# Uneven last projection pieces, and idle TensorE products between the last weight tiles of a one-layer kernel

## The chip, the cores and the metric

The kernel runs on all 8 cores of one Trainium2 chip, each core on 32 of the 256 tokens. The time is device microseconds of the slowest core. The kernel before takes 552.92 us (median of 3 runs, 552.77 to 553.12). Cores 0 to 3 are die 0 and cores 4 to 7 are die 1.

## The reference, cut to what matters

One layer: mixers and their output projection, a PEER expert layer, and then the per-layer input embedding. Only the last two lines of the layer matter for this change:

```
h = h + peer_ffn(rms_norm(h, norm_ffn[i]), ...)                    # 32 gathered experts per head and token
gate = jax.nn.sigmoid(rms_norm(h, norm_ple[i]) @ ple_gate[i])      # (256, 2048) @ (2048, 2048)
h = h + gate * (p[i] @ ple_proj[i])                                # (256, 256) @ (256, 2048)
```

All is float32. D_MODEL is 2048, PLE_DIM is 256.

## The kernel before, in words

**Layout.** A core keeps its 32 tokens by 2048 columns as a tile of 128 partitions by 512 columns: four blocks of 32 partitions, and block b holds columns 512b to 512b+511. `project` (L926) multiplies one tile of weights, 128 rows by 2048 columns (1 MB), in four products of 32 output partitions and 512 columns. They stand side by side in the array, so that the profile shows the four starting together, in two passes each, as 8 records per tile.

**Weights.** SyncE (SP) issues one DMA per tile in the order of the list `TILES`, into a ring of 10 slots or into areas beside it that have come free (`BESIDE`, `AREA`). The last tiles of the list (`LATE`) are gate tiles 8 to 15 and the two pieces of the second projection tile, `("proj", 1)` and `("proj", 2)`. They go into areas that the expert loop has left: SP waits for `v_used` to reach `LATE_FROM` (30), issues gate 8 to 15 one after another, waits for `v_used` 31, and issues the two proj pieces (L376). The source of a piece is a half of the rows of `w_proj[1]`, which the host has laid out so that each half of the columns of the four blocks lies together.

**The end of the program, engine by engine.** TensorE runs the 32 steps of the expert loop (L1236). Ahead of the last step it computes proj tile 0 in two halves (`project_half`, L1215: 256 columns in each of the four blocks, half 0 into bank 0 and half 1 into bank 5), then 5 idle products (`keep_awake(WARM)`, L1221: the 128x128 identity by itself into bank 6, which nobody reads). Two more calls of `keep_awake`, of 3 and 2 products, stand around the transposes of h. Then come the 16 gate tiles, accumulated in bank 3, and the two proj pieces, which add the second half of the contraction to banks 0 and 5. Each tile is waited for by its own semaphore, directly ahead of its products.

ScalarE waits for the last gate tile and then computes the sigmoid in two halves of 256 columns (L605). VectorE waits, for each half, for the proj piece and for the sigmoid, and then multiplies (L908) and adds h (L909). SP waits for each half's `out_ready` and stores that half (L390), 128 KB each, and at last waits for both stores. So the end of the program is this chain per half: gate tile 15, proj piece, multiply, add, store.

```
            for k in range(KC):
                project(tile("gate", k), OWNT[:, chunk(k), :], 3, k == 0, k == KC - 1).then_inc(tile_used, 1)
            for j in range(2):
                project_half(tile("proj", 1 + j), 1, j).then_inc(tile_used, 1)
```

TensorE takes its instructions in order: a product that stands ahead of a tile's wait is done before the tile is looked for.

Of the kernel before, what the change touches and what calls it, by code (L numbers as in the profile page):

```python
# [29 lines left out]
ALU = mybir.AluOpType  # L30
ACT = mybir.ActivationFunctionType
# [3 lines left out]
P = 128  # L35
# [3 lines left out]
B4 = P // Q  # L39
D = 2048  # L40
# [29 lines left out]
SLOTS = 5  # L70
LATE_FROM = 30
WARM = 5
NTAB = T + Q + T + Q
TAB_K, TAB_Q, TAB_IK, TAB_IQ = 0, T, T + Q, 2 * T + Q

# [53 lines left out]
def layer_kernel(nc, d, out):  # L129
# [64 lines left out]
    areas = [cut(ytreg, j * D, D) for j in range(2)] + [cut(stage, 2 * D, D)] + [cut(later, j * D, D) for j in (0, 1, 2, 3, 4, 5, 0, 1, 2)]  # L194
    areas += [cut(ytreg, j * D, D) for j in range(2)]
    freed = [PICKED[pick_slot(LATE_FROM - 3 + j // 2)][:, j % 2 * D:(j % 2 + 1) * D] for j in range(len(LATE) - 3)]
    areas += freed[:-1] + [freed[-1][:, j * D // 2:(j + 1) * D // 2] for j in range(2)]
    AREA = dict(zip(BESIDE, areas))

    YT = cut(ytreg, 0, KC, T)  # L200
# [50 lines left out]
    CAND2 = cut(work, 4352, PK * PK)  # L251
    OH = cut(work, 4608, 2 * PK, PK)
    SIG = cut(work, 0, BW)
    HALF = (slice(0, BW // 2), slice(BW // 2, BW))

    RSTDQ, SSQ, RSTDX, SSX = (SMALL[:, j:j + w] for j, w in ((0, 1), (1, 1), (2, 2), (4, 2)))
    KSCALE = cut(SMALL, 52, NH // 4, 8)
# [73 lines left out]
    def blocks(bank, b, width=BW):  # L331

        return ps[bank][Q * b:Q * (b + 1), 0:width]
# [7 lines left out]
    with ctx, nc.Block() as block:  # L341

        @block.sync
        def _(sp):
# [11 lines left out]
            for kind, k in TILES:  # L356
                if (kind, k) == ("out", 12):
                    sp.wait_ge(s_mm, 2)
                    load("gainf", GAINF, d["gainf"])
                for name, dst in late.get((kind, k), ()):  # L360
                    load(name, dst, d[name])
                if (kind, k) == IN_YT[0]:
                    sp.wait_ge(tile_used, used(("v", 7)))
                if (kind, k) == IN_STAGE[0]:
                    sp.wait_ge(score_mm, 1)
                if (kind, k) == IN_LATER[0]:
                    sp.wait_ge(part_used, PARTS * len(SPLIT))
                if (kind, k) == IN_FREED[0]:
                    sp.wait_ge(tile_used, used(("v", 15)))
                if (kind, k) == LATE[0]:  # L370
                    sp.wait_ge(v_used, LATE_FROM)
                if (kind, k) == LATE[-2]:
                    sp.wait_ge(v_used, LATE_FROM + 1)
                if (kind, k) in BESIDE:
                    src = d["w_proj"][1][:, (k - 1) * D // 2:k * D // 2] if kind == "proj" else d["w_" + kind][k]
                    sp.dma_start(AREA[kind, k], src).then_inc(beside_loaded[kind, k], 16)  # L376
                    continue
                n = RING_POS[kind, k]
                if n >= RING:

                    before = IN_RING[n - RING]
                    if before[0] in ("k", "ki"):
                        turn = TURN[INDEX_KEYS if before[0] == "ki" else before[1]]
                        sp.wait_ge(lo_ready, PARTS * (turn + 1))
                    else:
                        sp.wait_ge(tile_used, used(before))
                sp.dma_start(ring[:, n % RING, 0:width.get(kind, D)], d["w_" + kind][k]).then_inc(tile_loaded[n % RING], 16)  # L387
            for j in range(2):
                sp.wait_ge(out_ready, j + 1)
                sp.dma_start(out[:, HALF[j]], HN[:, HALF[j]]).then_inc(out_stored, 16)  # L390
            sp.wait_ge(out_stored, 32)

        @block.gpsimd
# [51 lines left out]
        def _(act):  # L445
# [156 lines left out]
            act.wait_ge(tile_used, used(("gate", KC - 1)))  # L602
            act.wait_ge(rstdh_ready, 2)
            for j in range(2):
                nc.scalar.activation(SIG[:, HALF[j]], ps[3][:, HALF[j]], ACT.Sigmoid, scale=RSTDH[:, 1:2]).then_inc(sig_ready, 1)  # L605

        @block.vector
        def _(dve):
            own = [0]

            def seq(ins):

                own[0] += 1
                ins.then_inc(dve_own, 1)
                dve.wait_ge(dve_own, own[0])
# [289 lines left out]
            for j in range(2):  # L905
                dve.wait_ge(tile_used, used(("proj", j + 1)))
                dve.wait_ge(sig_ready, j + 1)
                seq(nc.vector.tensor_tensor(SIG[:, HALF[j]], SIG[:, HALF[j]], ps[PROJBANK[j]][:, 0:BW // 2], ALU.mult))  # L908
                nc.vector.tensor_tensor(HN[:, HALF[j]], H[:, HALF[j]], SIG[:, HALF[j]], ALU.add).then_inc(out_ready, 1)  # L909

        @block.tensor
        def _(pe):
# [16 lines left out]
            def chunk(k):  # L929

                return 4 * (k % 4) + k // 4
# [278 lines left out]

            pe.wait_ge(sall_ready, 1)

            def project_half(w, k, j):
                for b in range(B4):
                    ins = mm(blocks(PROJBANK[j], b, BW // 2), PLET[:, k, :], w[:, BW // 2 * b:BW // 2 * (b + 1)], start=k == 0, stop=k == 1)  # L1215
                return ins

            def keep_awake(n):
# [5 lines left out]
            for g in range(PICKS):  # L1224
                if g == PICKS - 1:
                    first = tile("proj", 0)
                    project_half(first[:, 0:D // 2], 0, 0)
                    project_half(first[:, D // 2:D], 0, 1).then_inc(tile_used, 1)
                    keep_awake(WARM)
                if g < PICKS - 1:  # L1230
                    pe.wait_ge(picked[pick_slot(g)], 16 * (g // SLOTS + 1))
# [14 lines left out]
            keep_awake(2)  # L1246
            pe.wait_ge(h3t_ready, 1)
            for k in range(KC):
                project(tile("gate", k), OWNT[:, chunk(k), :], 3, k == 0, k == KC - 1).then_inc(tile_used, 1)

            for j in range(2):
                project_half(tile("proj", 1 + j), 1, j).then_inc(tile_used, 1)


def constants(core, gains):
# [88 lines left out]
```

## Time and profile before

| | us |
|---|---|
| Median of 3 runs | 552.92 |
| Profiled execution, its own time | 552.22 |
| Span of its slowest core (core 3) | 550.7 |
| Spans of the 8 cores | 548.4 to 550.7 |

The span runs from the first to the last instruction of a core. The profiled execution's own time is 1.52 us longer than the span of its slowest core. TensorE is busy for 61% of the span, the DMA engines move 331 GB/s over all of it, and the chain that ended last consists of DMA for 53% and of TensorE for 27%. In the timeline a row gives start, duration, engine, line, operation, and in brackets the idle time before it and what ended it. Matmul ends are modelled, so that the pace of a stage is better read from the starts.

### The profile page before, as it was taken

To read this page: it belongs to the slowest core of one execution; us is meant where nothing else is said; L and a number is where in the kernel's file an instruction comes from. 1 tells how busy PE (TensorE), PEld (TensorE's weight loads), DVE (VectorE), ACT (ScalarE), POOL (GpSimd) and SP (SyncE) were. 2 spreads that over 40 slices of the span, in tenths; PEclk is the share of its full clock that TensorE was granted. 3 is DMA by queue.
4 is the path that set the end of the run, shared out by engine and by line. 5 is a ranking of instruction groups with operands and counts; after the bars stand their busy time and mean duration, and the time that the engine had idled before them with its cause. 6 is when DMAs were issued, how large, how long until landed. Compare 5 with 4: busy or idle time off the path is not lost.

```text
span 550.7 us, 7230 instructions; the slowest of 8 cores (548.4 to 550.7 us)
## 1 busy us (share of the span) xinstructions
PE 335.1 (61%) x2640; PEld 195.1 (35%) x2640; DVE 194.4 (35%) x341; ACT 92.5 (17%) x218; POOL 150.3 (27%) x118
## 2 busy tenths in 40 slices
PE   4789999889999989766655003322332233222694
PEld 3577777776998948402102000000000000000230
DVE  2700521641654841000000764344334433444401
ACT  4423225332323311100011001000000000000010
POOL 2674656912446510000000123131221211311000
PEclk9999899999999999956565555555555555555697
DMA  8999999999999999999999999999999999999994
GB/s 241 336 335 342 335 342 323 320 333 346 342 332 340 338 341 336 343 335 340 345 337 326 339 328 345 343 343 339 349 339 350 340 339 348 346 336 339 324 343 161
DMA packets 21604, 182.53 MB, mean 331 GB/s; under 512 B 2545, under 2 KB 3089, under 8 KB 3649
## 3 DMA queue, kind: packets, MB, share of 16 engines
q1 hardware_dynamic: 16818, 114.96, 62.1%
q0 software_dynamic: 4752, 67.11, 35.5%
q8 instruction: 22, 0.36, 0.3%
q14 instruction: 12, 0.10, 0.1%
HBM read 181.80 MB, written 0.26 MB: 331 GB/s over the span
## 4 chain that ended last, share of the span: by engine, by line
DMA 53%; PE 27%; DVE 6%; SPq 5%; issue 4%; POOL 2%; ACT 2%; DVEq 0%; ACTq 0%; POOLq 0%
DMA stage<-in_uv,expert_index 28%; DMA ring<-in_w_query 6%; DMA ring<-in_w_out 6%; DMA ring<-in_w_k 5%; DMA stage<-in_w_gate 5%; PE bank L997 4%; PE bank L993 4%; PE bank L994 4%; SPq L387 3%; PE bank L926 3%; PE bank L1050 3%; DVE stage L890 3%; PE bank L1236 2%; DMA stage<-in_xtok 2%; SPq L376 2%
## 5 line engine op out<-in xcount | busy, mean ns | idle before, releaser
L1236 PE MATMUL bank<-later,work 128*32 128x512 f32 x160 | 37.8, 1034 | 106.7 <-DVE work L893 106.1
L419 POOL TENSOR_TENSOR w_lo<-ring,w_hi 128x512 fp32r<-128x512 f32 x64 | 86.9, 1385 | 51.9 <-ACT w_hi L454 51.5
L398 POOL DMA_INDIRECT later<-in_uv,expert_index x19 | 31.4, 1651 | 148.2 <-PE bank L1236 82.5
L926 PE MATMUL bank<-ring,own_t 128*32 128x512 f32 x384 | 58.3, 723 | 22.0 <-DMA ring<-in_w_query 13.0
L993 PE MATMUL bank<-x_hi,w_hi 128*128 128x256 f32 x256 | 66.7, 292 | 3.2 <-ACT w_hi L454 3.2
L890 DVE SCALAR_TENSOR_TENSOR later<-later,work 128x2048 f32<-128x2048 f32 x20 | 45.8, 2292 | 57.9 <-DMA later<-in_uv,expert_index 57.9
L994 PE MATMUL bank<-x_lo,w_hi 128*128 128x256 f32 x256 | 65.0, 286 | 0.0
L1236 PE MATMUL bank<-stage,work 128*32 128x512 f32 x96 | 23.2, 1057 | 50.1 <-DVE work L893 50.1
L1236 PEld LDWEIGHTS bank<-later,work 128*32 128x32 f32 x160 | 4.5, 138 | 137.8 <-issue 137.8
L993 PEld LDWEIGHTS bank<-x_hi,w_hi 128*128 128x128 f32 x256 | 49.7, 194 | 6.9 <-issue 6.7
L454 ACT ACTIVATE w_hi<-ring 128x512 fp32r<-128x512 f32 (+1 forms) x68 | 38.4, 610 | 80.7 <-DMA ring<-in_w_k 51.2
L994 PEld LDWEIGHTS bank<-x_lo,w_hi 128*128 128x128 f32 x256 | 49.8, 194 | 0.0
L997 PE MATMUL bank<-x_hi,w_lo 128*128 128x256 f32 x256 | 42.2, 287 | 2.8 <-POOL w_lo L419 2.8
L890 DVE SCALAR_TENSOR_TENSOR stage<-stage,work 128x2048 f32<-128x2048 f32 x12 | 27.5, 2294 | 37.7 <-DMA stage<-in_uv,expert_index 37.7
L997 PEld LDWEIGHTS bank<-x_hi,w_lo 128*128 128x128 f32 x256 | 35.6, 194 | 3.7 <-issue 3.5
L598 ACT ACTIVATE admissible<-admissible 128x1 f32<-128x1 f32 x32 | 6.5, 203 | 179.4 <-DVE later L890 108.5
L403 POOL TENSOR_TENSOR small<-small,const 128x8 f32<-128x8 f32 (+3 forms) x9 | 10.1, 1124 | 95.6 <-DVE small L618 85.9
L926 PEld LDWEIGHTS bank<-ring,own_t 128*32 128x32 f32 x384 | 11.9, 120 | 57.0 <-issue 55.7
L1050 PE MATMUL bank<-work,stage 128*128 128x256 f32 x128 | 30.0, 386 | 2.0 <-ACT work L482 1.9
L1236 PEld LDWEIGHTS bank<-stage,work 128*32 128x32 f32 x96 | 2.8, 140 | 70.5 <-issue 70.5
L1050 PEld LDWEIGHTS bank<-work,stage 128*128 128x128 f32 x128 | 23.6, 190 | 8.4 <-issue 5.6
L398 POOL DMA_INDIRECT stage<-in_uv,expert_index x12 | 11.2, 936 | 48.2 <-PE bank L1236 47.6
(203 smaller groups left out, 350.3 us busy)
## 6 DMA issues: line engine op xcount, KB each, us to landing
ring<-in_w_k SPq DMA_DIRECT2D x16, 1024.0 KB, 24.7
ring<-in_w_q SPq DMA_DIRECT2D x16, 1024.0 KB, 24.6
ring<-in_w_query SPq DMA_DIRECT2D x13, 1024.0 KB, 32.7
ring<-in_w_v SPq DMA_DIRECT2D x12, 1024.0 KB, 20.4
ring<-in_w_out SPq DMA_DIRECT2D x11, 1024.0 KB, 25.1
ring<-in_w_idx SPq DMA_DIRECT2D x8, 1040.0 KB, 27.5
ring<-in_w_gate SPq DMA_DIRECT2D x8, 1024.0 KB, 34.2
stage<-in_w_gate SPq DMA_DIRECT2D x4, 1024.0 KB, 22.4
```

The costliest lines, as they stand in the source:

```text
L376: sp.dma_start(AREA[kind, k], src).then_inc(beside_loaded[kind, k], 16)
L387: sp.dma_start(ring[:, n % RING, 0:width.get(kind, D)], d["w_" + kind][k]).then_inc(tile_loaded[n % RING], 16)
L398: nc.gpsimd.indirect_dma_start(PICKED[pick_slot(n)], None, d["uv"], bass.IndirectOffsetOnAxis(ap=IDX[:, n:n + 1], axis=0)).then_inc(picked ...
L419: nc.gpsimd.tensor_tensor(low, w, high.bitcast(F32), ALU.subtract).then_inc(lo_ready, 1)
L454: nc.scalar.activation(high, w, ACT.Copy).then_inc(hi_ready, 1)
L890: nc.vector.scalar_tensor_tensor(out=row, in0=row, scalar=1.0, in1=HN2R, op0=ALU.mult, op1=ALU.mult, accum_out=COEF[:, 0, g:g + 1]).then_i ...
L926: ins = mm(blocks(bank, b), lhsT, w[:, BW * b:BW * (b + 1)], start=first, stop=last)
L993: mm(dst, WH[:, u, c], XH[:, k, :], start=k == 0, stop=False)
L994: mm(dst, WH[:, u, c], XL[:, k, :], start=False, stop=False)
L997: ins = mm(dst, WL[:, u, c], XH[:, k, :], start=False, stop=k == KC - 1)
L1050: ins = mm(ps[YBANK[m][pr % 3]][:, e * T:(e + 1) * T], XTOK[:, kt, P * c:P * (c + 1)], PT[:, kt, m, :], start=kt == 0, stop=kt == TT - 1)
L1236: ins = mm(blocks(PEERBANK, b), DG[:, g, :], PICKED[pick_slot(g)][:, D + BW * b:D + BW * (b + 1)], start=g == 0, stop=g == PICKS - 1)
```

## The change

The pieces of the last proj tile have 384 and 128 columns per block in place of 256 and 256. That holds for the DMAs of the pieces (768 KB and 256 KB), their areas and their host layout, for the TensorE products of proj tiles 0 and 1, and for the sigmoids, the multiplies, the adds and the two stores (192 KB and 64 KB). Further, idle products are added: 4 ahead of gate tile 14, 7 ahead of gate tile 15, 3 ahead of the first proj piece and 1 ahead of the second. Every one stands ahead of the wait for the tile's DMA.

```diff
+AWAKE = {KC - 2: 4, KC - 1: 7}
+CUT = (0, 3 * BW // 4, BW)
...
-    areas += freed[:-1] + [freed[-1][:, j * D // 2:(j + 1) * D // 2] for j in range(2)]
+    areas += freed[:-1] + [freed[-1][:, B4 * CUT[j]:B4 * CUT[j + 1]] for j in range(2)]
...
-    HALF = (slice(0, BW // 2), slice(BW // 2, BW))
+    PIECE = tuple(slice(a, b) for a, b in zip(CUT, CUT[1:]))
...
-                    src = d["w_proj"][1][:, (k - 1) * D // 2:k * D // 2] if kind == "proj" else d["w_" + kind][k]
+                    src = d["w_proj"][1][:, B4 * CUT[k - 1]:B4 * CUT[k]] if kind == "proj" else d["w_" + kind][k]
...
-                sp.dma_start(out[:, HALF[j]], HN[:, HALF[j]]).then_inc(out_stored, 16)
+                sp.dma_start(out[:, PIECE[j]], HN[:, PIECE[j]]).then_inc(out_stored, 16)
...
-                nc.scalar.activation(SIG[:, HALF[j]], ps[3][:, HALF[j]], ACT.Sigmoid, scale=RSTDH[:, 1:2]).then_inc(sig_ready, 1)
+                nc.scalar.activation(SIG[:, PIECE[j]], ps[3][:, PIECE[j]], ACT.Sigmoid, scale=RSTDH[:, 1:2]).then_inc(sig_ready, 1)
...
-                seq(nc.vector.tensor_tensor(SIG[:, HALF[j]], SIG[:, HALF[j]], ps[PROJBANK[j]][:, 0:BW // 2], ALU.mult))
-                nc.vector.tensor_tensor(HN[:, HALF[j]], H[:, HALF[j]], SIG[:, HALF[j]], ALU.add).then_inc(out_ready, 1)
+                seq(nc.vector.tensor_tensor(SIG[:, PIECE[j]], SIG[:, PIECE[j]], ps[PROJBANK[j]][:, 0:CUT[j + 1] - CUT[j]], ALU.mult))
+                nc.vector.tensor_tensor(HN[:, PIECE[j]], H[:, PIECE[j]], SIG[:, PIECE[j]], ALU.add).then_inc(out_ready, 1)
...
-            def project_half(w, k, j):
+            def project_piece(w, k, j):
+                n = CUT[j + 1] - CUT[j]
                 for b in range(B4):
-                    ins = mm(blocks(PROJBANK[j], b, BW // 2), PLET[:, k, :], w[:, BW // 2 * b:BW // 2 * (b + 1)], start=k == 0, stop=k == 1)
+                    ins = mm(blocks(PROJBANK[j], b, n), PLET[:, k, :], w[:, n * b:n * (b + 1)], start=k == 0, stop=k == 1)
                 return ins
...
-                    project_half(first[:, 0:D // 2], 0, 0)
-                    project_half(first[:, D // 2:D], 0, 1).then_inc(tile_used, 1)
+                    project_piece(first[:, 0:B4 * CUT[1]], 0, 0)
+                    project_piece(first[:, B4 * CUT[1]:D], 0, 1).then_inc(tile_used, 1)
...
             for k in range(KC):
+                keep_awake(AWAKE.get(k, 0))
                 project(tile("gate", k), OWNT[:, chunk(k), :], 3, k == 0, k == KC - 1).then_inc(tile_used, 1)
 
             for j in range(2):
-                project_half(tile("proj", 1 + j), 1, j).then_inc(tile_used, 1)
+                keep_awake(3 - 2 * j)
+                project_piece(tile("proj", 1 + j), 1, j).then_inc(tile_used, 1)
```

## Rows read from the trace of the kernel before

**Rows 1.** Spans and granted TensorE clock, by core: two of the eight cores.

```profile
core 0: 550.0 us, clock 0.741
...
core 6: 550.2 us, clock 0.721
```

**Rows 2.** The chain that ended last, core 3: start, duration, what.

```profile
516.74 26.91 DMA stage<-in_w_gate
```

**Rows 3.** Timeline of core 3 from gate tile 10 to the end.

```profile
534.21 2.33 PE L926 MATMUL bank<-later,own_t 128*32 128x512 f32 x16
...
536.31 2.33 PE L926 MATMUL bank<-stage,own_t 128*32 128x512 f32 x16
...
539.90 1.26 PE L926 MATMUL bank<-stage,own_t 128*32 128x512 f32 x8 [1.26 <-DMA stage<-in_w_gate]
...
543.78 1.93 PE L926 MATMUL bank<-stage,own_t 128*32 128x512 f32 x8 [2.62 <-DMA stage<-in_w_gate]
...
545.46 1.83 PE L1215 MATMUL bank<-later,ple_t 128*32 128x256 f32 x16
...
545.89 0.84 ACT L605 ACTIVATE work<-bank,small 128x256 f32<-128x256 f32 x2 [20.53 <-PE bank L926]
...
546.77 0.42 DVE L908 TENSOR_TENSOR work<-work,bank 128x256 f32<-128x256 f32 x1 [22.10 <-ACT work L605]
547.29 0.42 DVE L909 TENSOR_TENSOR hn<-h,work 128x256 f32<-128x256 f32 x1
547.63 0.41 DVE L908 TENSOR_TENSOR work<-work,bank 128x256 f32<-128x256 f32 x1
547.79 1.20 SPq L390 DMA_DIRECT2D out<-hn  x2
548.15 0.42 DVE L909 TENSOR_TENSOR hn<-h,work 128x256 f32<-128x256 f32 x1
```

**Rows 4.** Core 3 by stretches: busy times, then granted clock, DMA share, GB/s.

```profile
540.00:543.00 3.00, 1.16 (x8) 0.07 (x7) 0.00 (x0) 0.00 (x0) 0.00 (x0) 0.81 0.78 270
...
544.00:546.00 2.00, 2.00 (x16) 0.40 (x8) 0.00 (x0) 0.11 (x1) 0.00 (x0) 0.50 0.07 29
...
547.00:550.00 3.00, 0.29 (x4) 0.00 (x0) 1.37 (x4) 0.00 (x0) 0.00 (x0) 0.81 0.25 87
```

**Rows 5.** Timeline of core 6, then of core 0: gate tiles 14 and 15.

```profile
540.79 1.26 PE L926 MATMUL bank<-stage,own_t 128*32 128x512 f32 x8 [1.97 <-DMA stage<-in_w_gate]
543.30 1.94 PE L926 MATMUL bank<-stage,own_t 128*32 128x512 f32 x8 [1.25 <-DMA stage<-in_w_gate]
...
540.40 1.93 PE L926 MATMUL bank<-stage,own_t 128*32 128x512 f32 x8 [1.96 <-DMA stage<-in_w_gate]
543.14 1.93 PE L926 MATMUL bank<-stage,own_t 128*32 128x512 f32 x8 [0.81 <-DMA stage<-in_w_gate]
```

**Rows 6.** Timeline of core 3 at clock 1.00: last expert step, idle products, add.

```profile
521.15 1.06 PE L1236 MATMUL bank<-later,work 128*32 128x512 f32 x8 [0.58 <-DMA later<-in_uv,expert_index]
522.14 0.94 PE L1221 MATMUL bank<-const 128*128 128x128 f32 x6
522.34 0.69 DVE L897 TENSOR_TENSOR h<-h,bank 128x512 f32<-128x512 f32 x1 [4.07 <-PE bank L1236]
```

**Rows 7.** One line's instructions, core 3: ns min/median/max, first and last start.

```profile
L1221 PE MATMUL bank<-const x20: 275/275/583, 518.8 to 524.6; 128*128 128x128 f32 x20
...
L1206 PE MATMUL bank<-subkeys,work x8: 421/421/553, 298.9 to 300.6; 128*128 128x128 f32 x8
```

**Rows 8.** Core 3 by stretches, around L1206.

```profile
298.00:301.00 3.00, 2.13 (x9) 1.78 (x8) 0.00 (x0) 0.60 (x1) 0.00 (x0) 0.50 1.01 355
```

**Rows 9.** The DMAs of the two proj pieces, core 3: issue, time to landing.

```profile
L376 SPq DMA_DIRECT2D later<-in_w_proj x2: 328/437/546, 518.0 to 518.4; - x2
...
DMA to landing us min/median/max: 26.9/27.4/27.8
```

**Rows 10.** Core 3 by stretches, the first of the two stores.

```profile
548.50:549.50 1.00, 0.00 (x0) 0.00 (x0) 0.07 (x1) 0.00 (x0) 0.00 (x0) 0.81 0.39 136
```

More of the change, by code:

```diff
@@ L1309 @@
     gains = np.concatenate([norm_mix.reshape(KC, P).T, gple, qk_a.T, qk_b.T], axis=1)
+    proj = np.asarray(ple_proj)[0].reshape(2, P, B4, BW)
     shared = {
@@ L1321 @@
         "w_query": c(np.asarray(peer_query)[0].reshape(KC, P, D)),
-        "w_proj": c(np.asarray(ple_proj)[0].reshape(2, P, B4, 2, BW // 2).transpose(0, 1, 3, 2, 4).reshape(2, P, D)),
+        "w_proj": np.concatenate([proj[..., a:b].reshape(2, P, -1) for a, b in zip(CUT, CUT[1:])], axis=2),
         "w_gate": c(np.asarray(ple_gate)[0].reshape(KC, P, D)),
```

## The prediction

> **What bounds the kernel now.** I read the spans by core first: core 3 ends last, 550.7 us after its start, and cores 0 and 6 end 0.7 and 0.5 us earlier [rows 1]. The reader is to see that the slowest core is one of several near ties, so that anything which delays another core by more than half a microsecond makes that one the slowest. Then I read the end of the chain of waits. It hangs for 26.91 us on one transfer, the DMA of gate tile 15, until 543.65, and everything behind it is the tail that this change touches [rows 2]. The timeline gives the tail of core 3 in full [rows 3]: tile 15 starts at 543.78, the first proj piece at 545.46, so the tile takes 1.68; the first multiply starts at 546.77, the last add ends at 548.57, and the span ends 2.13 later with the second store. The sigmoid starts at 545.89 and its first half is done in about half of 0.84, at 546.3, so the first multiply waits for the proj piece and not for the sigmoid.
>
> The stretches tell why tile 15 takes 1.68 [rows 4]. From 540 to 543 TensorE was busy for 1.16 of 3 us and kept 0.81 of its clock; from 544 to 546 it was granted 0.50, the 1.2 GHz level. At 0.81 two tiles take 2.10 (starts at 534.21 and 536.31 [rows 3]), 1.05 each. So the tail runs slowed down after an idle wait, and on core 0 tile 14 is slow too, by its modelled 1.93 against 1.26 on core 6 [rows 5].
>
> The last view is the spacing of the last two tiles, as the new products stand between them: 3.88 us on core 3 [rows 3], 2.74 on core 0 and 2.51 on core 6 [rows 5].
>
> **The change, part by part.**
>
> *Price of an idle product.* One product is two records. At full clock six of them fill 0.94 with a last record of 0.275 [rows 6, 7], so the pace is (0.94 - 0.275)/5 = 0.133 per record and 0.27 per product. At clock 0.50 eight records of the same shape start over 1.7 us [rows 7, 8], 0.24 per record and 0.48 per product; these have changing weights, so that 0.48 is an upper value. No row shows the shape at 0.81. By a straight line in 1/clock it is 0.133 + 0.107 x 0.235 = 0.158 per record, 0.31 per product (bounds 0.27 and 0.48).
>
> *Four products ahead of tile 14.* On core 3 tile 13 streams until 536.31 + 2.10 = 538.41 and tile 14 starts at 539.90 [rows 3]. 4 x 0.31 = 1.25 ends at 539.66. The DMA wait hides them, with 0.2 us to spare. Later loads do not wait for tile 14's products, since the last issues stand at 518.0 to 518.4 [rows 9], so a small delay would matter only through the next step.
>
> *Seven products ahead of tile 15.* Tile 14 and the products take 1.05 + 7 x 0.31 = 3.24 us from tile 14's start. Tile 15 can start at the later of that and its landing. Core 3: 539.90 + 3.24 = 543.14, before 543.78: hidden. Core 6: 540.79 + 3.24 = 544.03 against 543.30: 0.73 late. Core 0: 540.40 + 3.24 = 543.64 against 543.14: 0.50 late. The bounds: with 0.27 per product tile 15 is 0.45 late on core 6, with 0.48 per product and a slow tile 14 (1.68 + 3.36 = 5.04) it is 2.5 late.
>
> The Trainium skill, "TensorE: Matmul & The Clock Gate", section "Part 2: What happens when you issue a matmul", says that TensorE may fetch the next weights while a product is still streaming, so that a run of products is paced by its columns alone. By the rows at full clock a record costs 0.133, some 0.03 more than a quarter of what four times its columns cost, and that gives the 0.31 and the sum below; by the rule a product at 0.81 costs 0.26 and the sum is the first rival's 552.8. I keep the rows of these very products.
>
> *Tile 15 and the first proj piece, from the start of tile 15 to the first multiply.* Before: 1.68 + 0.86 (256 columns at 0.50, half of 1.68 less rounding) + 0.45 until VectorE starts = 2.99, as 546.77 - 543.78 [rows 3]. After, at clock 0.81: tile 15 1.05; three products 3 x 0.31 = 0.94, now on the path; 384 columns 0.75 x 1.05 = 0.79; and the way to VectorE. At full clock that is 0.34, since the last expert step starts at 521.15, streams 0.86 and lets the add start at 522.34 [rows 6] (0.86 is half of 1.68 within rounding); between 0.34 and 0.45 I take 0.38. Sum 3.16, that is 0.17 more than before. The faster clock gives back 0.63 on tile 15, and the three products and the wider piece take it again. The bounds are the two clocks: at 1.00 it is 0.86 + 0.80 + 0.64 + 0.34 = 2.64 (0.35 less than before), at 0.50 it is 1.68 + 1.44 + 1.29 + 0.45 = 4.86 (1.87 more). I take 0.81, as the rows grant it before the idle wait and again from 547 on [rows 4].
>
> *Landing of the first piece.* The two DMAs are issued at 518.0 and 518.4 and land 26.9 and 27.8 later [rows 9]. The first is the one at 26.9, 544.9, as its products start at 545.46; the second lands at 546.2. In between the DMA engines are busy for only 0.07 [rows 4], so that one of the sixteen is still working off its share. 256 KB more in the first piece are half of the second: I place its landing at 545.55, within 544.9 and 546.2. TensorE gets there at 543.78 + 1.05 + 0.94 = 545.77. So it is hidden, but by 0.2 us, and the three products are its cover.
>
> *The second piece.* One product and 128 columns take 0.31 + 0.26 behind the first piece's columns, plus 0.38: 0.95. VectorE is ready for it 0.38 + 0.655 + 0.475 = 1.51 behind them (below). Hidden by 0.56.
>
> *Sigmoid and VectorE.* The first sigmoid is ready some 2.0 after tile 15's start (1.05, then 0.4 to ScalarE as before, then 0.42 for 256 columns and 0.14 for 128 more), where the piece is ready at 3.16: hidden. VectorE needs 0.42 for 256 columns [rows 3] and 0.69 for 512 [rows 6], so 0.135 per 128. Before, the four starts are 0.52, 0.34 and 0.52 apart and the last lasts 0.42: 1.80. After: 0.655 + 0.475 + 0.385 + 0.285 = 1.80. No change.
>
> *The stores.* Only the last is on the path. The first store of 128 KB keeps the DMA engines busy for 0.39 [rows 10]; 64 KB would take half, and I count 0.15 less (bounds 0.20 less and, if the 192 KB store of 0.58 is still on the engines, 0.10 more: it is issued only 0.59 ahead of the second where it was 0.86).
>
> The Trainium skill, "DMA: Bandwidth & Descriptors", section "Anatomy of one DMA — SWDGE (gpsimd) path", puts most of a small transfer's time into the receipt of the last write and little into its size. The span that ends 2.13 behind the last add for 0.39 of transfer bears it out. By the rule alone a smaller last store gives next to nothing and the sum is 553.3; by the rows it gives the 0.15.
>
> *Proj tile 0, and the issues.* The same columns in other pieces, ahead of a wait for the last expert rows that leaves TensorE idle for 0.58 [rows 6]. SP's issues keep count and place, only sizes change; POOL's queue is untouched. Nothing.
>
> **The sum.** Core 3: 550.7 + 0 + 0.17 - 0.15 = 550.72. Core 6: 550.2 + 0.73 + 0.02 = 550.95. Core 0: 550.0 + 0.50 + 0.02 = 550.52. The slowest core becomes core 6, 0.25 later than core 3 was. The profiled execution took 552.22, 1.52 more than its span: 550.95 + 1.52 = 552.47 against 552.22. The median of the runs is 552.92, 0.70 above that execution, and the same 0.25 puts it at 553.2.
>
> **The rivals.**
>
> *The products or the clock are better: 552.6.* If a product is paced by its columns alone, it costs at 0.81 a quarter of a tile's 1.05, 0.26. Then tile 15 on core 6 starts at 540.79 + 1.05 + 1.84 = 543.68, 0.38 late, the way from there to the multiply takes 3.01, and with the store core 6 ends at 550.2 + 0.38 + 0.02 - 0.15 = 550.45 and core 3 at 550.57: 552.8. If the clock is 1.00, it is better still. At full clock tile 15 on core 6 starts at 540.79 + 0.86 + 1.86 = 543.51, 0.21 late, and then saves 0.35 and 0.15: 549.9. Core 3 waits for the piece until about 545.6, then 0.64 + 0.34: multiply at 546.6, 0.2 less, and 0.15: 550.35. That is 0.35 less than 550.7, so 552.6. For it: the full clock stood from 521 on. Against: 0.81 was the level before and after the idle wait [rows 4].
>
> *The landing takes the place: 553.6.* If the larger first piece lands with the last straggler, at 546.2, the first multiply of core 3 starts at 546.3 + 0.79 + 0.38 = 547.47, 0.70 later than before; less 0.15 that is +0.55, and 553.5, or 553.7 where the straggler is later by 0.2. For it: the late landings above. Against: the straggler's share of the added bytes is only half of the piece. It decides from a landing later than 545.8.
>
> *The products do not hold the clock: 556.2, slower.* Then they cost at 0.50 what they were to save. On core 0 the clock is low at tile 14 already: 540.40 + 1.68 + 7 x 0.48 = 545.44, 2.30 late; the rest takes 4.86 in place of 2.99, less 0.15: 550.0 + 2.30 + 1.87 - 0.15 = 554.0, 3.3 above 550.7. That is 556.2. If it falls only behind the products, the 1.87 alone gives 550.7 + 1.87 - 0.15 = 552.4, thus 554.6. It decides at the start of tile 15: granted 0.50 there is this case. For it: light load ran at a low clock on core 0 [rows 5]. Against: with the products TensorE is busy for nearly the whole of the wait in which it was busy for 1.16 of 3 us [rows 4].
>
> **How the numbers follow.** A measurement of this kernel can tell some 0.2%, 1.1 us, from no change. Forecast 0.54 (its own range 552.8 to 553.7), the better prices 0.24, landing 0.12, clock not held 0.07; 0.03 is left for a gain from elsewhere, as other landings of the same DMAs. The range 552.2 to 554.0 holds the first three with the bounds of the product's price, and leaves out most of the last two. Below 551.8 lies only the rest and a tail of the second: faster 0.05. Above 554.0 lie the clock not held and a tail of the landing: slower 0.08. Within: 0.87.
>
> **What would show it.** Right: granted clock 0.81 at tile 15 and at the proj pieces; tile 15 starting without a DMA wait, about 3.2 us after tile 14, on the cores whose last tiles land close together; the first multiply about 3.2 behind tile 15's start; the four VectorE steps 1.80 in all. Wrong: clock 0.50 or 1.00 there, products paced other than 0.31, a DMA wait ahead of the 384-column piece, or a time below 552.4, which would mean that the 0.63 on tile 15 is kept and the products cost next to nothing.

## The result: 554.16 us, slower by 0.24%

The changed kernel takes 554.16 us (median of 8 runs, 553.12 to 555.07), the kernel before 552.87 beside it. The ratio is 1.0024, with a 95% interval of 1.0014 to 1.0034. The forecast was 553.2, +0.25 us; measured is +1.29. The range ended at 554.0.

The profiled execution took 553.63, its spans are 549.8 to 552.1, and the slowest core is core 4 where it was core 3. In some executions of either kernel, above all on other chips, pairs of cores have a mean granted clock near 0.70 and take 5 to 8 us longer; where the experiments below speak of undisturbed cores, these are left out.

Spans and granted clock of two cores, changed kernel (as rows 1):

```profile
core 0: 551.9 us, clock 0.749
...
core 4: 552.1 us, clock 0.752
```

The chain that ended last, changed kernel, core 4 (start, duration, what; as rows 2):

```profile
517.79 23.66 DMA stage<-in_w_gate
541.46 0.14 issue
541.59 1.26 PE bank L928 x8
542.85 2.08 PE bank L1224 x14
544.94 1.19 PE bank L928 x8
546.12 1.02 PE bank L1224 x6
547.15 0.97 PE bank L1218 x8
```

The chain no longer hangs on the landing of gate tile 15. It hangs on that of tile 14, at 541.46, and from there on TensorE is never free: tile 14, seven idle products (14 records of L1224), tile 15, three idle products, the first piece. Some 3.1 us of the chain are idle products.

The timeline of the same core, changed kernel (as rows 3):

```profile
541.59 1.26 PE L928 MATMUL bank<-stage,own_t 128*32 128x512 f32 x8 [1.19 <-DMA stage<-in_w_gate]
...
542.78 2.15 PE L1224 MATMUL bank<-const 128*128 128x128 f32 x14
...
544.87 1.26 PE L928 MATMUL bank<-stage,own_t 128*32 128x512 f32 x8
...
546.05 1.09 PE L1224 MATMUL bank<-const 128*128 128x128 f32 x6
...
547.08 1.00 PE L1218 MATMUL bank<-later,ple_t 128*32 128x384 f32 x8
...
548.28 0.55 DVE L910 TENSOR_TENSOR work<-work,bank 128x384 f32<-128x384 f32 x1 [23.54 <-PE bank L1218]
...
548.94 0.56 DVE L911 TENSOR_TENSOR hn<-h,work 128x384 f32<-128x384 f32 x1
549.42 0.28 DVE L910 TENSOR_TENSOR work<-work,bank 128x128 f32<-128x128 f32 x1
549.80 0.29 DVE L911 TENSOR_TENSOR hn<-h,work 128x128 f32<-128x128 f32 x1
```

The row of tile 15 at 544.87 has no bracket: it waited for no DMA. The issue of its DMA, with the time to landing, on the same core:

```profile
L378 SPq DMA_DIRECT2D stage<-in_w_gate x1: 435/435/435, 518.3 to 518.3; - x1
...
DMA to landing us min/median/max: 25.6/25.6/25.6
```

It had landed at 518.3 + 25.6 = 543.9. The products held it for 0.97, where tile 15 started 0.13 behind its landing before (543.78 behind 543.65 [rows 2, 3]). The clock did what the change wants of it. By stretches, same core (busy times, granted clock, DMA share, GB/s; as rows 4):

```profile
541.00:544.00 3.00, 2.41 (x17) 1.41 (x18) 0.00 (x0) 0.00 (x0) 0.00 (x0) 0.81 0.68 268
544.00:547.00 3.00, 3.00 (x22) 1.76 (x20) 0.00 (x0) 0.69 (x2) 0.00 (x0) 0.81 0.09 37
```

It was 0.50 there before [rows 4]. All eight cores of the changed kernel show tile 15 with a modelled 1.26; before, all eight showed 1.85 to 1.94.

**A measure that the DMAs do not blur.** The landing of tile 15 scatters by microseconds between cores and executions. I therefore read, on each core of a profile, the time from the landing of tile 15 (issue plus time to landing) to the end of the core's span, and call it the tail. Before, it is 7.0 or 7.1 on all eight cores, mean 7.04. In the changed kernel it is 7.2 to 8.2, mean 7.72. Of the 0.7 that the mean tail grew, 0.35 is tile 15 held behind its landing (0.48 on the mean, 0.13 before), 0.44 is the way from its start to the first multiply (3.41 against 2.97), and 0.08 less comes behind that.

The 1.4 us between the two profiled slowest cores divide like this: tile 15 landed at 543.65 before and 543.9 after, 0.3; from landing to tile 15 it took 0.13 and now 0.97, 0.8; from there to the end it took 6.9 and now 7.2, 0.3. But that is one core. Core 0 ended at 551.9, only 0.2 earlier, and was hardly held: its tile 15 landed at 544.5 and started 0.2 later. Timeline, changed kernel, core 0:

```profile
544.71 1.26 PE L928 MATMUL bank<-stage,own_t 128*32 128x512 f32 x8
```

Without the hold core 0 would have been the slowest, so the hold made this execution some 0.2 us longer, and not 0.8. The other 1.2 is on core 0 a landing 0.9 later than that of core 3 before, and 0.3 behind it.

### The profile page after: what moved, and what is told of

It reads as the page before. It is cut to its first block, busy times and chain, and to the rows that moved or that the text cites. A ratio compares the mean times of both kernels' runs of the same rounds, so it can differ in the third digit from the quotient of the medians.

```text
span 552.1 us, 7290 instructions; the slowest of 8 cores (549.8 to 552.1 us)
## 1 busy us (share of the span) xinstructions
PE 335.6 (61%) x2670; PEld 197.1 (36%) x2670; DVE 192.7 (35%) x341; ACT 92.8 (17%) x218; POOL 146.2 (26%) x118
## 4 chain that ended last, share of the span: by engine, by line
DMA 51%; PE 28%; SPq 6%; DVE 6%; issue 4%; POOL 2%; ACT 2%; DVEq 0%; POOLq 0%; ACTq 0%
DMA stage<-in_uv,expert_index 28%; DMA ring<-in_w_out 6%; DMA ring<-in_w_query 6%; DMA ring<-in_w_k 5%; PE bank L999 4%; DMA stage<-in_w_gate 4%; PE bank L995 4%; PE bank L996 4%; SPq L378 3%; SPq L389 3%; PE bank L1052 3%; PE bank L928 3%; DVE stage L892 3%; PE bank L1239 2%; DMA const<-in_const 2%
## 5 line engine op out<-in xcount | busy, mean ns | idle before, releaser
L400 POOL DMA_INDIRECT later<-in_uv,expert_index x19 | 21.6, 1134 | 152.6 <-PE bank L1239 86.9
L400 POOL DMA_INDIRECT stage<-in_uv,expert_index x12 | 17.2, 1435 | 48.3 <-PE bank L1239 47.7
```

Source lines behind the costliest of these rows:

```text
L400: nc.gpsimd.indirect_dma_start(PICKED[pick_slot(n)], None, d["uv"], bass.IndirectOffsetOnAxis(ap=IDX[:, n:n + 1], axis=0)).then_inc(picked ...
```

## The experiments

The changed kernel was run twice more, the kernel before was profiled once more, and nine variants were run, two of them more than once. They ran on chips other than the first, where the medians lie between 553 and 567 us. I compare the mean span of the undisturbed cores, those whose mean clock is above 0.726, execution by execution, and leave out the few executions with fewer than three such cores. The third column is against the kernel before on the same chip at the same time, with the standard error of the difference. The filter is a little kinder to kernels with more products, as these raise the mean clock by some 0.003 to 0.008.

| kernel | tail, mean of 8 cores | undisturbed cores, us | ratio, 95% interval |
|---|---|---|---|
| before (first, again) | 7.04, 6.99 | 0 | 1 |
| changed, first | 7.72 | | 1.0024 (1.0014 to 1.0034) |
| changed, again | 7.31 | +0.62 ± 0.35 | 1.0045 (1.0003 to 1.0087) |
| changed, third | 7.15 | +0.08 ± 0.24 | 0.9974 (0.9936 to 1.0011) |
| e1: cut only | 7.38 | +0.36 ± 0.29 | 1.0028 (0.9994 to 1.0062) |
| e2: products only | 7.28 | +0.04 ± 0.24 | 1.0020 (0.9989 to 1.0051) |
| e3: none ahead of tile 15 | 8.05 | +0.97 ± 0.31 | 1.0025 (0.9996 to 1.0054) |
| e4: none ahead of the pieces | 6.96 | +0.02 ± 0.30 | 1.0044 (1.0006 to 1.0082) |
| e5: 14 ahead of tile 15 | 8.35 | | one execution |
| e6: 4, 4, 0; 256 and 256 | 6.60, 6.60 | -0.17 ± 0.26, -0.50 ± 0.23 | 1.0050 (1.0007 to 1.0093), 1.0011 (0.9959 to 1.0062) |
| e7: 4, 4, 0; 320 and 192 | 6.49, 6.66, 6.58 | +0.14 ± 0.26, -0.53 ± 0.23, -0.60 ± 0.26 | 1.0011 (0.9965 to 1.0056), 0.9932 (0.9871 to 0.9994), 0.9964 (0.9931 to 0.9997) |
| e8: 4 in place of 7 | 7.15 | -0.08 ± 0.23 | 0.9960 (0.9891 to 1.0029) |
| e9: e7 without the 4 ahead of tile 14 | 6.82 | | one execution |

(e6 was timed twice and e7 three times; their entries stand in that order. The tail is of one profiled execution each.)

The ratios have intervals of 0.3 to 0.7% on either side, mostly wider than the effects. The tail column carries the reading, and the third column is its check by time: in eleven of its twelve entries it agrees with the tail's distance from 7.0 within about one standard error, and in the twelfth, the first of e7, it is off by 2.5. Without the limit of three cores e8 reads +0.35 ± 0.41 and the second e7 -0.33 ± 0.24.

The time of the slowest core does not follow as well. Besides the first comparison, three ratios lie above 1 with their whole interval: the changed kernel again, e4, and the first e6, although e4 and e6 have short tails. Where all eight cores are undisturbed, the median is 561.57 for e1, 561.58 for e2, 562.78 for e3 and 562.04 for e4, against 560.95 for the kernel before beside them. So the tail tells what the end of the program does on a core; a gain or loss of the whole kernel is not shown by it alone.

**e1, the cut alone.**

```diff
-AWAKE = {KC - 2: 4, KC - 1: 7}
+AWAKE = {}
-                keep_awake(3 - 2 * j)
```

> The 384 and 128 columns alone, no added idle product. Theory A (the seven products hold gate tile 15 back, and the tail behind it is longer): nothing holds tile 15 back here, the clock is 0.50 at tile 15 as before on most cores, so from tile 15 to the first multiply it is 1.68 + 1.29 + 0.45 = 3.42 in place of 2.99, and with 0.12 less for the store this is +0.3 us against the kernel before. Rival B (the uneven pieces make the last DMAs land later, as the changed kernel's last landings were about 0.8 us later): +1.0 us or more, with tile 15 landing later than before. Rival C (the later landings were chance): as A, with landings scattered around the old ones.

The tail is 7.38, +0.34 on the kernel before. Timeline, cut only, core 3:

```profile
552.57 1.87 PE L928 MATMUL bank<-stage,own_t 128*32 128x512 f32 x8 [2.02 <-DMA stage<-in_w_gate]
...
554.46 1.89 PE L1218 MATMUL bank<-later,ple_t 128*32 128x384 f32 x16
...
556.16 0.56 DVE L910 TENSOR_TENSOR work<-work,bank 128x384 f32<-128x384 f32 x1 [22.87 <-PE bank L1218]
```

From tile 15 to the first multiply it is 3.59, where 2.99 was the time before [rows 3]. The wider piece has more to stream, and it also lands later: on all eight cores the first piece lands 1.8 to 2.0 behind tile 15, where the 256-column piece landed 1.2 to 1.4 behind it. So the cut lengthens the tail by itself. The undisturbed cores are 0.36 ± 0.29 up, which is the tail; rival B asked for +1.0 or more by DMAs that land later as a whole, and has little room left.

**e2, the products alone.**

```diff
-CUT = (0, 3 * BW // 4, BW)
+CUT = (0, BW // 2, BW)
```

> All added idle products (4, 7, 3, 1), but pieces of 256 and 256 columns as before. Theory A: tile 15 starts no sooner than 3.28 us after tile 14, the clock is 0.81, and from tile 15 to the first multiply it is 1.19 + 1.03 + 0.53 + 0.41 = 3.16 in place of 2.99; with 0.5 to 0.9 of holding back on the slowest core this gives +0.7 to +1.0 us against the kernel before. Rival B (it was the uneven pieces): -0.2 to +0.2 us. Rival C: as A.

Seven cores have tails of 6.9 to 7.1, so with narrow pieces, and at the clock of 1.00 that all eight had at tile 15 here, the products cost nothing and bring nothing; no run shows them with narrow pieces at 0.81. The eighth core shows the first half of the rival "the products do not hold the clock". Timeline, products only, core 3:

```profile
546.64 1.94 PE L928 MATMUL bank<-stage,own_t 128*32 128x512 f32 x8 [1.01 <-DMA stage<-in_w_gate]
...
548.51 3.12 PE L1224 MATMUL bank<-const 128*128 128x128 f32 x14
551.55 1.07 PE L928 MATMUL bank<-stage,own_t 128*32 128x512 f32 x8
```

The clock was 0.50 from 546.5 to 549, four products ahead of tile 14 notwithstanding; the seven then took 3.0 us, tile 15 waited 2.25 behind its landing at 549.3, and the tail was 9.1. By tile 15 the clock was back at 1.00, so the other half of the rival, the slow way to the first multiply, did not come. The expected +0.7 to +1.0 did not come either; it was worked out for 0.81, and the clock was 1.00.

**e3, none ahead of tile 15.**

```diff
-AWAKE = {KC - 2: 4, KC - 1: 7}
+AWAKE = {KC - 2: 4}
```

> The changed kernel without its seven products ahead of gate tile 15 (4 ahead of tile 14 and 3 and 1 ahead of the pieces stay). Theory A: tile 15 starts 0.1 us after its landing on every core. Where the clock stays 0.81 the core gains 0.5 to 0.9 us on the changed kernel; where it falls to 0.50 ahead of tile 15, the way to the first multiply is 1.7 + 1.45 + 1.29 + 0.45 = 4.9 in place of 3.4, and the core loses more than it gains. So the slowest core decides: +0.3 us against before if no core falls, +1.5 to +1.9 if one does. Rival B: as the changed kernel, +1.3, whatever the clock.

Tile 15 starts 0.06 to 0.22 behind its landing on every core. On four of the eight the clock is low at tile 15, on a fifth right behind it, and the tails of these five are 8.1 to 9.3. Timeline and stretch, none ahead of tile 15, core 3:

```profile
550.78 1.93 PE L928 MATMUL bank<-stage,own_t 128*32 128x512 f32 x8 [2.23 <-DMA stage<-in_w_gate]
...
552.65 1.65 PE L1224 MATMUL bank<-const 128*128 128x128 f32 x6
...
554.23 1.51 PE L1218 MATMUL bank<-later,ple_t 128*32 128x384 f32 x8
...
555.94 0.56 DVE L910 TENSOR_TENSOR work<-work,bank 128x384 f32<-128x384 f32 x1 [25.07 <-PE bank L1218]
```

```profile
550.50:556.00 5.50, 5.22 (x23) 2.12 (x24) 0.06 (x1) 0.84 (x2) 0.00 (x0) 0.50 0.10 41
```

At 0.50 the way to the first multiply is 5.16. The three products ahead of the pieces are dear at that clock. The undisturbed cores are 0.97 up, the tail 1.0. Taken over all profiles, products ahead of tile 15 keep the clock at it: with four or more ahead of tile 14 and four or more ahead of tile 15, none of 96 cores (12 profiles) was at 0.50 at tile 15; without the latter it was four of eight here, and with no added products it was all eight in the first profile of the kernel before, seven in the second and six in e1.

**e4, none ahead of the pieces.**

```diff
-                keep_awake(3 - 2 * j)
```

> The changed kernel without the 3 and 1 products ahead of the proj pieces (4 and 7 ahead of the gate tiles stay). Theory A: the first piece follows tile 15 at once, 1.05 + 0.79 + 0.40 = 2.24 to the first multiply in place of 3.41, if the piece has landed; the pieces landed 2.0 to 2.8 us behind tile 15 in the changed kernel, so part of the 1.17 becomes a DMA wait: 0.5 to 1.0 us less than the changed kernel, +0.3 to +0.8 against before. Rival D (the three products lie wholly in the wait for the piece): no gain on the changed kernel, +1.3 against before, with the piece's products starting 2.1 us or more behind tile 15.

The tail is 6.96 on the mean. Timeline, none ahead of the pieces, core 1, which kept clock 0.81 and has a tail of 7.0, where in the changed kernel's first profile the cores at 0.81 have 7.2 to 8.2:

```profile
553.88 1.26 PE L928 MATMUL bank<-stage,own_t 128*32 128x512 f32 x8
...
555.23 1.26 PE L1218 MATMUL bank<-later,ple_t 128*32 128x384 f32 x16
...
556.42 0.55 DVE L910 TENSOR_TENSOR work<-work,bank 128x384 f32<-128x384 f32 x1 [22.34 <-PE bank L1218]
```

The way to the first multiply is 2.54 and not 3.41, although tile 15 still lags its landing (553.2) by 0.68. The piece landed at 555.1 and was used at 555.23: the DMA takes back 0.3 of the 1.17. So the three products were on the path, with about 0.87 of their 1.0. Rival D, by which the piece's products start 2.1 or more behind tile 15, falls by the traces (1.35 here, 0.9 to 1.9 on the eight cores); the time does not decide it, as the mean of the undisturbed cores is level with the kernel before, but the ratio is 1.0044.

The same run shows that the hold of tile 15, up to 0.9, costs nothing by itself. Timeline, none ahead of the pieces, core 3, with the landing of its tile 15:

```profile
552.62 1.26 PE L928 MATMUL bank<-stage,own_t 128*32 128x512 f32 x8
553.69 1.26 PE L1218 MATMUL bank<-later,ple_t 128*32 128x384 f32 x16
```

```profile
L378 SPq DMA_DIRECT2D stage<-in_w_gate x1: 632/632/632, 524.6 to 524.6; - x1
...
DMA to landing us min/median/max: 27.1/27.1/27.1
```

Tile 15 landed at 551.7 and was held for 0.9, as long as on core 4 of the changed kernel, yet the tail is 7.0 and not 8.2. The piece, which lands 1.9 behind tile 15, can start at its landing all the same. It is the hold and the three products together, 0.9 + 2.2, that reach beyond the piece's landing.

**e5, the seven doubled.**

```diff
-AWAKE = {KC - 2: 4, KC - 1: 7}
+AWAKE = {KC - 2: 4, KC - 1: 14}
```

> The changed kernel with 14 products ahead of gate tile 15 in place of 7. If the products hold tile 15 back (theory A), tile 15 starts 1.19 + 14 x 0.298 = 5.4 us after tile 14 on every core, and the end comes about 2 us later than in the changed kernel; the way from tile 15 to the first multiply stays at 3.41. If tile 15 were held by its DMA, the spacing would stay at 3.3 and nothing would change.

Timeline, fourteen products, core 4:

```profile
548.93 1.06 PE L928 MATMUL bank<-stage,own_t 128*32 128x512 f32 x8 [0.28 <-DMA stage<-in_w_gate]
549.92 3.39 PE L1224 MATMUL bank<-const 128*128 128x128 f32 x28
553.25 1.06 PE L928 MATMUL bank<-stage,own_t 128*32 128x512 f32 x8
```

The spacing of tiles 14 and 15 is 4.31 or 4.32 on all eight cores, set by the products alone, and the tail is 7.9 to 8.7. It is 4.3 and not 5.4 because the clock is 1.00: 28 records in 3.33, 0.119 each. Seven more products take 1.57 more (3.33 against the 1.76 of seven at this clock, below), 0.112 per record, and hold tile 15 back by just that.

**The changed kernel again, and a third time.**

> The changed kernel once more, beside the others of this call, for its spans core by core. From the landing of gate tile 15 to a core's end it took 7.72 us on the mean of eight cores, against 7.04 before; the rest of its +1.3 us was a landing about 0.7 us later. If the later landing comes with the change (rival B), the spans' mean over cores and runs is 1.2 to 1.5 us above that of the kernel before; if it was chance (rival C), it is 0.5 to 0.9 above.

> The changed kernel, a third time. Theory A says that it loses on the mean undisturbed core what the tail loses, 0.7 us, and more on the slowest core, because tile 15 is held back by up to 1.0 us on the cores whose tile 14 came last: +1.0 to +1.5 us in the median of undisturbed runs. If the difference between mean core and slowest core was chance, it is +0.7 in both.

> The kernel before, profiled on this chip: from the landing of tile 15 to the end 7.0 us on each core again (7.04 in its first profile), whatever the landing. If the tail of the kernel before were itself scattered by 0.5 us or more, the tails of the other kernels would prove nothing.

The kernel before has tails of 6.9 to 7.1 on the other chip too, mean 6.99: the measure stands. The changed kernel again was 0.62 ± 0.35 up, within the 0.5 to 0.9 that was expected if the later landing had been chance. But the third time it was level, on the mean core and on the slowest (561.91 against 561.79 where all eight cores are undisturbed), and the mean landing of tile 15 in its profile, 551.6, is that of the kernel before on the same chip. Both expectations, +1.0 to +1.5 and +0.7, missed. Timeline and stretch, changed kernel for the third time, core 7:

```profile
548.89 1.07 PE L928 MATMUL bank<-stage,own_t 128*32 128x512 f32 x8 [1.12 <-DMA stage<-in_w_gate]
549.89 1.83 PE L1224 MATMUL bank<-const 128*128 128x128 f32 x14
551.65 1.07 PE L928 MATMUL bank<-stage,own_t 128*32 128x512 f32 x8
552.64 0.94 PE L1224 MATMUL bank<-const 128*128 128x128 f32 x6
553.51 0.85 PE L1218 MATMUL bank<-later,ple_t 128*32 128x384 f32 x8
```

```profile
548.00:551.00 3.00, 2.11 (x18) 1.30 (x19) 0.00 (x0) 0.00 (x0) 0.00 (x0) 1.00 0.79 313
```

The clock is 1.00, on six of the eight cores here. So tile 15 follows tile 14 after 2.76 in place of 3.28, and the way to the first multiply is 2.9 in place of 3.41. The second profile has both levels in one execution: its four cores at 1.00 have tails of 6.9 to 7.1, its four at 0.81 have 7.3 to 7.8. That is how the same kernel has a mean tail of 7.72 in one execution and 7.15 in another: what this change costs in the tail hangs on whether 0.81 or 1.00 is granted at the end.

**e6, e7 and e8: fewer products, other cuts.**

```diff
-AWAKE = {KC - 2: 4, KC - 1: 7}
+AWAKE = {KC - 2: 4, KC - 1: 4}
-CUT = (0, 3 * BW // 4, BW)
+CUT = (0, BW // 2, BW)           # e6; in e7 (0, 5 * BW // 8, BW); e8 keeps the cut
-                keep_awake(3 - 2 * j)     # e6 and e7; e8 keeps it
```

> 4 products ahead of tile 14, 4 ahead of tile 15, none ahead of the pieces, pieces of 256 and 256. Theory A: tile 15 can start 1.19 + 1.19 = 2.4 us after tile 14, which is hidden on nearly every core; where the clock stays 0.81, tile 15 is through 0.6 us sooner, the first piece starts at its landing, about 1.25 + 0.1 behind that of tile 15, the second piece's landing at +2.5 sets the end: landing of tile 15 to the end 6.65 in place of 7.04, -0.4 us against before. Rival E (four products do not keep the clock): 7.0 as before, 0.50 at tile 15, no gain.

> As the last, with pieces of 320 and 192 columns. The first piece lands 1.55 to 1.6 us behind tile 15 and the second at 2.5, so both paths meet: 6.6 us from the landing of tile 15 to the end where the clock stays 0.81, 7.1 where it falls; -0.4 us against before at best. If the piece's landing does not move with its size (against theory A), it is as with 256 and 256, 6.65.

> The changed kernel with 4 in place of 7 products ahead of tile 15 (pieces of 384 and 128 and the 3 and 1 products ahead of them stay). Theory A: tile 15 starts 0.1 us after its landing; then 1.19 + 1.03 + 0.79 + 0.40 = 3.41 at clock 0.81 and 2.92 at 1.00, and 4.0 to the end: 7.3 at 0.81, 6.9 at 1.00, against 7.04 before: 0 to +0.3 us against before, 0.4 to 0.7 less than the changed kernel on the mean core. If holding tile 15 back cost nothing, it is as the changed kernel, +1.3 us.

> Pieces of 320 and 192 columns, 4 products ahead of tile 14 and 4 ahead of tile 15, none ahead of the pieces, timed again: its first timing left +-0.5% open. From the landing of tile 15 to the end it took 6.49 us on the mean of eight cores against 7.04 before. Theory A: 0.5 us less than the kernel before, ratio 0.9990. Rival (what the tail gains is lost elsewhere, as its spans were not below those of before): 1.000 or above.

> As the first of this call, with pieces of 256 and 256, timed again. From the landing of tile 15 to the end it took 6.60 us. Theory A: 0.4 us less than the kernel before, ratio 0.9992; rival: 1.000 or above.

> Pieces of 320 and 192, 4 and 4 products ahead of tiles 14 and 15, none ahead of the pieces, a third time. Theory A: 0.4 to 0.5 us below the kernel before on the mean undisturbed core, and as much or more on the slowest, ratio 0.9990; rival: no gain on the slowest core.

Timeline, e7 for the second time, core 0:

```profile
543.89 1.07 PE L928 MATMUL bank<-stage,own_t 128*32 128x512 f32 x8 [0.33 <-DMA stage<-in_w_gate]
...
545.45 0.75 PE L1218 MATMUL bank<-later,ple_t 128*32 128x320 f32 x8 [0.49 <-DMA later<-in_w_proj]
...
546.39 0.53 PE L1218 MATMUL bank<-later,ple_t 128*32 128x192 f32 x8 [0.19 <-DMA later<-in_w_proj]
546.40 0.49 DVE L910 TENSOR_TENSOR work<-work,bank 128x320 f32<-128x320 f32 x1 [21.62 <-PE bank L1218]
```

Each tile and each piece now waits for its DMA and for nothing else; the first multiply comes 2.51 behind tile 15 in place of 2.99, the tail is 6.5 in place of 7.0. The tails of e7 (6.49 to 6.66) and e6 (6.60) are the shortest. By time, two of e7's three timings lie below 1 with their whole interval; the first does not. Where all eight cores are undisturbed, the slowest core gives 561.23 against 561.28 for the kernel before, 552.55 against 552.48, and 560.55 against 561.79: a gain in the last alone. The three differences on undisturbed cores, weighted, are -0.35 ± 0.14 (-0.27 ± 0.15 without the limit of three cores); against the changed kernel beside it e7 is at -0.5 ± 0.4 and -0.7 ± 0.3. So e7 ends some 0.4 us sooner on the mean core, as its tail says, but a gain in the kernel's time is not shown. Four in place of seven products alone (e8) give a tail of 7.15, that of the changed kernel's third profile, and are level with the kernel before.

**e9, e7 without the four ahead of tile 14.**

```diff
-AWAKE = {KC - 2: 4, KC - 1: 4}
+AWAKE = {KC - 1: 4}
```

> As the first of this call, without the 4 products ahead of tile 14. Before the change the clock fell during tile 14 on core 0 and ahead of tile 15 on others. If the four ahead of tile 14 are needed, one to four cores show 0.50 at tile 14 or 15 (modelled 1.93 per tile), and on these the tail is 7.0 or more; if not, it is 6.5 on all eight.

Timeline, e9, core 2:

```profile
545.69 1.94 PE L928 MATMUL bank<-stage,own_t 128*32 128x512 f32 x8 [2.65 <-DMA stage<-in_w_gate]
547.56 2.08 PE L1224 MATMUL bank<-const 128*128 128x128 f32 x8
549.57 1.94 PE L928 MATMUL bank<-stage,own_t 128*32 128x512 f32 x8
```

On cores 2 and 5 tile 14 is slow, on core 2 tile 15 too, held by four products at 0.50 to a tail of 8.2. The other seven have 6.4 to 7.3. Over all profiles, tile 14 was at 0.50 on 7 of 32 cores without products ahead of it, and on 2 of 104 with four of them. So the four help, and are no guarantee.

## Why the prediction was wrong

The step that failed is the term from tile 15 to the first multiply: 3.16 forecast, 0.17 more than before, and 3.41 measured, on all eight cores. The changeover between products in 32-column blocks and products over the full array was not in the sum. With it the mean tail grew by 0.7, where the prediction's own terms, applied to all eight cores of its profile, give 0.3 (0.30 of hold, 0.17 of way, 0.15 less for the store). The difference of 0.4, of which 0.27 is the way, mends that much of the 1.04 us between forecast and result and puts the forecast at 553.6, still inside the range. What carried the result past 554.0 is not in any term: the sum laid one execution's landings under the new kernel and gave the slowest of eight cores no spread. How much of it was the change is open (below).

By its own steps:

- **Price of an idle product: the total right, by luck.** 0.31 was worked out for clock 0.81; seven took 544.87 - 542.78 = 2.09, 0.30 each. But three took 547.08 - 546.05 = 1.03, 0.34 each. Four more products, eight records, cost 1.06, so that the pace is 0.133 per record and 0.27 per product, and some 0.23 comes once per group, whatever its size. At 1.00 it is the same: three take 0.87, seven 1.76, fourteen 3.33, thus 0.112 per record and 0.2 once. The prediction read 0.133 at full clock from a run of six records, which spread a part of what comes once over five; its 0.158 for 0.81 was too dear as a pace and by chance about right for a group of seven. The Trainium skill's rule of weights fetched ahead ("TensorE: Matmul & The Clock Gate", "Part 2: What happens when you issue a matmul") gave 0.26 per product; the trace agrees with it for the pace, 0.27. With 0.26 alone the spacing would have come out at 2.89 and not 3.28, short by what comes once per group and on the tile ahead.
- **Seven products ahead of tile 15: mechanism and spacing right, the slowest core not foreseen.** 3.24 was forecast, 3.28 measured, on seven of eight cores. The forecast's 1.05 for tile 14 was 0.14 too small and its price 0.10 too dear. The mean hold came as forecast too, 0.35 against 0.30. The step laid the spacing over the landings of one execution, where the most held core ended at 550.95, only just above the old slowest. In the next execution the held core 4 was the last, but core 0, not held, was only 0.2 behind it. e4 shows besides that a hold of up to 0.9 is free once the three products behind it are gone.
- **From tile 15 to the first multiply: the step that failed.** 3.16 was forecast and 3.41 measured. Tile 15 took 1.18 until the first idle product could start, not 1.05; the three took 1.03 and not 0.94; piece and way to VectorE 1.20 and not 1.17. The changeover costs 0.13 on the tile ahead and 0.23 in the group, whatever the group's size; the too dear pace hid 0.13 of it.
- **Clock: right for the first chip, but only one of two cases.** 0.81 was taken and came. On the others 1.00 was common; the profiles of the changed kernel there have mean tails of 7.15 and 7.31. The prediction had priced 1.00, as a rival.
- **Landing of the first piece: right.** 1.90 behind the landing of tile 15 was forecast (545.55 behind 543.65), 1.8 to 2.0 came, and it was hidden behind the three products. e4 shows that with them gone it is what comes next.
- **Sigmoid and VectorE: right.** 1.81 for 1.80 in VectorE.
- **Stores: too large.** The end came 0.12 sooner behind the last add on the slowest core, but 0.07 on the mean of eight (2.03 for 2.10), where 0.15 was forecast by the rows and next to nothing by the other reckoning; it fell between the two. (The section that the prediction cites for the latter is on GpSimd's path; these stores are issued by SyncE.)
- **The slow rival was real in part.** It occurred on single cores of variants: e2's core 3 had its products at 0.50 but tile 15 at 1.00, e9's core 2 had both at 0.50, and five cores of e3, without the seven, had the slow way behind. In the three profiles of the changed kernel no core was at 0.50 at tile 15.

**What stays open.** Of the 1.29 us between the medians, the mean tail explains 0.68. In the changed kernel's first profile the mean landing was 0.7 later too (543.38 against 542.65). That profile has the highest mean span of its kernel's eight executions, 551.1 where all eight together have 550.5; the one profile of the kernel before has 549.7. So the later landing looks like chance, and the later comparisons show no such shift beyond their errors of 0.3. But then 0.4 to 0.6 of the 1.29 lies in the slowest core's distance from the mean, and whether the change or chance put it there is not settled, as no run repeats it on the first chip. Nor is it settled why the third comparison of the same two kernels is level, beyond the clock of 1.00, nor what decides between 0.81 and 1.00 at the end of the program.

## What to carry to other kernels

An idle product that keeps the clock up is surely free only while it ends before the data that it waits beside; count it from when the tile ahead of it can start, on the core where the two tiles lie closest, and give it no more than that gap. Count a group of them as a pace times their number plus what the changeover costs once. Behind the last big landing little is left to hide them: three cost 0.87 of their 1.0 here, and made an earlier hold costly that was free without them. Cut the last transfers so that each piece's work ends when the next piece lands, and judge such a change by the time from the last big landing to the end, core by core, before trusting a median of the slowest of eight.

## What the runs showed of the hardware

Four things were not expected. A changeover from products in 32-column blocks to products over the full array costs 0.13 to 0.14 us at clock 0.81 on the tile ahead (1.18 for a tile that alone takes 1.05), and a group of full-array products costs 0.23 beyond its pace. The last transfers end on few DMA engines: in the changed kernel's core 4 they are 9% busy from 544 to 547, while tile 15 lands at 543.9 and the last piece 2.5 later, and the first piece's landing moves with its size, 1.25 us behind tile 15 for 256 columns, 1.6 for 320 and 1.9 for 384. The same program is granted 0.81 at its end on some cores and 1.00 on others, which moves its last 7 us by 0.6. And these two levels come by pairs of cores: in all 17 profiles cores 0 and 1, 2 and 3, 4 and 5, 6 and 7 share one at tile 14 where neither is at 0.50, also where two pairs of a die differ (in e6, from 552 to 554, cores 0 and 1 have 0.81 and cores 2 and 3 have 1.00).
